# Rotary embedding: the sine products on VectorE in place of GpSimd

## The chip, the cores and the metric

The kernel runs on the eight cores of one Trainium2 chip. Each core works on its own part of the frames, and the cores exchange nothing. A time is in device microseconds (us) and is that of the slowest of the eight cores. TensorE does the matrix products, VectorE, ScalarE and GpSimd the elementwise work, and SyncE (SP) starts nearly all of the transfers.

## What is computed

One layer of a streaming encoder on a sequence of 1024 frames of width 1024, in float32: RMSNorm, one input projection that yields queries, keys, values and gates for two groups of heads, rotary positions on all queries and keys, two kinds of attention, gates, an output projection, the residual and a last RMSNorm. Cut to what matters here:

```
def apply_rope(x, cos, sin):
    ...
    x1, x2 = jnp.split(xf, 2, axis=-1)
    rot = jnp.concatenate([-x2, x1], axis=-1)
    return (xf * c + rot * s).astype(x.dtype)
...
q_a = apply_rope(q_a.reshape(B, S, SWA_HEADS, HEAD_DIM), cos, sin)
k_a = apply_rope(k_a.reshape(B, S, SWA_KV_HEADS, HEAD_DIM), cos, sin)
q_b = apply_rope(q_b.reshape(B, S, DIFF_HEADS, 2, HEAD_DIM), cos, sin)
k_b = apply_rope(k_b.reshape(B, S, DIFF_HEADS, 2, HEAD_DIM), cos, sin)
```

A rotary step is therefore two products, one with a cosine table and one, with the halves of each head swapped, with a sine table whose first half has its sign turned, and one sum.

## The kernel before

Each core has 128 frames of its own (two chunks of 64) and needs the group B keys of all 1024 frames, which it computes itself in eight tiles of 128 frames, ("kb", 0) to ("kb", 7). Its queries are one tile for each group, ("qb", 0) and ("qa", 0), and the keys of the sliding window are two small tiles, ("ka", 0) and ("ka", 1). These twelve tiles are the list ROPES, and each goes through one rotary step. The first ten are 128 frames by 512 columns, the last two 128 by 128.

All matrix products are made from operands that are split into a high and a low part. For each piece of a weight or of the input (512 KB), a transfer brings it to one of the five slots of `raw`, ScalarE writes the high part (L793), and VectorE the low part, the difference (L991, L994). TensorE multiplies three combinations of the parts.

The order of the work on every engine is one list, PLAN, written out by hand. Each engine walks the list and picks the steps that are its own, so the order in a queue is that of the list, and an engine that waits holds all that is behind it. Four kinds of entry make a rotary step:

- ("rope", which): ScalarE evacuates the projection from PSUM to `rope_raw` with the row's inverse root as scale (L793). Then VectorE multiplies it with the cosine table into `rope_cos` (L1012), and GpSimd multiplies the swapped halves with the sine table into `rope_sin`, in two products of 128x256 (L1226). For the two small tiles these are 128x64.
- ("sum", which): VectorE adds both (L1023), waiting for rope_cos_ok and rope_sin_ok.
- ("turn", which): TensorE waits for the sum (rope_ok) and transposes the tile (L657, or L653 for the small ones).
- ("turned", which): ScalarE and VectorE evacuate the transposed tile into its high part (L793) and low part (L1028).

All three buffers hold two tiles. A step r may begin once the sum of step r - 2 is done, and VectorE's cosine product also waits until TensorE has transposed tile r - 2, since the sum is written over `rope_cos`.

Around the change the plan has, for the middle tiles (`n` counts from 0 to 4):

```
plan += [("rope", ROPES[n + 2]), ("turned", ROPES[n]), ("square", n + 4), ("sum", ROPES[n + 2]), ("split", coming[n])]
plan += [("keys", t, half, half + KD // 2), ("turn", ROPES[n + 1])]
```

So TensorE alternates between half of a key tile (twelve products) and one set of transposes, while VectorE does a cosine product, a low part of a transposed tile, a sum and a split. Step 9, ("qb", 0), has its sum behind one more split. The step of ("qa", 0) stands between the first maximum (L1060 to L1066) and the first normalisation of the scores (L1071 to L1078, the scaled folds `comb`), and those of the ("ka") tiles stand in front of the third maximum.

GpSimd has little else to do: the inverse roots of the row norms (L1193, L1194), two clearings, two gates and the remainders of the attention weights of the first two heads (L509). It is the inverse roots that ScalarE's evacuations wait for.

Of the kernel before, what the change touches and what calls it, by code (L numbers as in the profile page):

```python
# [20 lines left out]
ALU = mybir.AluOpType  # L21
# [4 lines left out]
P = 128  # L26
S = 1024
D = 1024
HD = 64
# [3 lines left out]
HALF = 512  # L33
# [9 lines left out]
FREQS = HD // 2  # L43
# [3 lines left out]
OWN, WIN = NS, NS + 1  # L47
# [6 lines left out]
ROPE_NO = {r: n for n, r in enumerate(ROPES)}  # L54
# [132 lines left out]
def build(nc, pieces, norm_w, cos_t, sin_t, mask_t, wmask_t, sinks, lam_t, subln_w, final_w, x_own, out):  # L187
    with ExitStack() as ctx:
# [8 lines left out]
        sin = keep("sin", [P, N_ROWS, 2, FREQS])  # L197
# [41 lines left out]
        with ExitStack() as middle:  # L239
# [3 lines left out]
            rope_raw = keep("rope_raw", [P, 2, HALF], F32, middle)  # L243
            rope_cos = keep("rope_cos", [P, 2, HALF], F32, middle)
            rope_sin = keep("rope_sin", [P, 2, HALF], F32, middle)
# [40 lines left out]
        table_in = sem("table_in")  # L286
# [11 lines left out]
        evac_ok = sem("evac_ok")  # L298
        rope_cos_ok = sem("rope_cos_ok")
        rope_sin_ok = sem("rope_sin_ok")  # L300
        rope_ok = sem("rope_ok")
# [657 lines left out]
        def _(dve):  # L959
# [11 lines left out]
            for st in PLAN:  # L971
                if st == ("split", EARLY_PIECES[0]):
                    for n, (piece, first, last) in enumerate(EARLY):
# [3 lines left out]
                        if piece[0] in SCALED:  # L977
                            ins = nc.vector.scalar_tensor_tensor(out=lo[:, cols], in0=src, scalar=nw[:, k:k + 1],  # L978
                                                                 in1=hi[:, cols].bitcast(F32), op0=ALU.mult, op1=ALU.subtract)
                        else:  # L980
                            ins = nc.vector.tensor_tensor(lo[:, cols], src, hi[:, cols].bitcast(F32), ALU.subtract)
                        ins.then_inc(early_lo, 1)
                if st[0] == "split" and st[1] not in POOL_LO and st[1] not in EARLY_PIECES:
                    piece = st[1]
                    n = NUMBER[piece]
                    src = raw[:, n % RAW_SLOTS, :]
                    dve.wait_ge(hi_ok, hi_count(piece))
                    hi, lo = parts_of(piece)
                    if piece[0] in SCALED:
                        for cols, k in scaled_runs(piece):  # L990
                            ins = nc.vector.scalar_tensor_tensor(out=lo[:, cols], in0=src[:, cols], scalar=nw[:, k:k + 1],  # L991
                                                                 in1=hi[:, cols].bitcast(F32), op0=ALU.mult, op1=ALU.subtract)
# [3 lines left out]
                if st[0] == "rope":  # L996
                    which = st[1]
                    r = ROPE_NO[which]
                    t = which[1] if which[0] == "kb" else OWN if which[0] in ("qb", "qa") else WIN + which[1]
                    width = P if which[0] == "ka" else HALF  # L1000
                    pairs = 2 * width // HD
                    if r == 0:
                        dve.wait_ge(table_in, 32)
                    dve.wait_ge(evac_ok, r + 1)
                    if r >= 2 and ROPES[r - 2][0] in ("qb", "kb"):

                        dve.wait_ge(turn_ok, turns.index(ROPES[r - 2]) + 1)
                    if r >= 2:
                        dve.wait_ge(rope_ok, r - 1)
                    table = cos[:, t, :].unsqueeze(1).broadcast_to([P, pairs, FREQS])  # L1010
                    by_cos = rope_cos[:, r % 2, 0:width]
                    nc.vector.tensor_tensor(by_cos.rearrange("p (g f) -> p g f", f=FREQS),  # L1012
                                            rope_raw[:, r % 2, 0:width].rearrange("p (g f) -> p g f", f=FREQS), table,
                                            ALU.mult).then_inc(rope_cos_ok, 1)
                if st[0] == "sum":
                    which = st[1]
                    r = ROPE_NO[which]
                    width = P if which[0] == "ka" else HALF
                    by_cos = rope_cos[:, r % 2, 0:width]
                    dve.wait_ge(rope_cos_ok, r + 1)  # L1020
                    dve.wait_ge(rope_sin_ok, r + 1)
                    dst = by_cos if which[0] in ("qb", "kb") else q_a[:] if which[0] == "qa" else k_a[:, which[1], :]
                    nc.vector.tensor_tensor(dst, by_cos, rope_sin[:, r % 2, 0:width], ALU.add).then_inc(rope_ok, 1)  # L1023
                if st[0] == "turned":
                    which = st[1]
# [157 lines left out]
        def _(pool):  # L1183
# [16 lines left out]
            for st in PLAN:  # L1200
# [6 lines left out]
                if st[0] == "square":  # L1207
                    t = st[1]
                    pool.wait_ge(square_ok, rows_count(t))
                    inverse_root(rstd[:, t:t + 1], ms[:, t:t + 1], ss[:, t:t + 1], 1.0 / D, NORM_EPS, rstd_ok)  # L1210
                if st[0] == "rope":
                    which = st[1]
                    r = ROPE_NO[which]
                    t = which[1] if which[0] == "kb" else OWN if which[0] in ("qb", "qa") else WIN + which[1]
                    width = P if which[0] == "ka" else HALF
                    heads = width // HD
                    if r == 0:
                        pool.wait_ge(table_in, 32)
                    pool.wait_ge(evac_ok, r + 1)
                    if r >= 2:  # L1220
                        pool.wait_ge(rope_ok, r - 1)
                    src = rope_raw[:, r % 2, 0:width].rearrange("p (h m f) -> p h m f", m=2, f=FREQS)
                    dst = rope_sin[:, r % 2, 0:width].rearrange("p (h m f) -> p h m f", m=2, f=FREQS)
                    for m in range(2):
                        table = sin[:, t, m, :].unsqueeze(1).broadcast_to([P, heads, FREQS])
                        ins = nc.gpsimd.tensor_tensor(dst[:, :, m, :], src[:, :, 1 - m, :], table, ALU.mult)  # L1226
                    ins.then_inc(rope_sin_ok, 1)
                if st[0] == "zero":

                    pool.wait_ge(proj_ok, NS // 2)  # L1230
# [135 lines left out]
```

## Time and profile before

| what | value |
|---|---|
| median of three runs | 193.08 us (192.99 to 194.99) |
| profiled execution, its own time | 193.68 us |
| its span, from the first to the last instruction on the slowest core (core 4) | 191.9 us |
| spans of the eight cores | 179.2 to 191.9 us |
| TensorE busy on core 4 | 179.8 us, 94% of the span |
| VectorE busy on core 4 | 132.8 us, 69% |
| ScalarE busy on core 4 | 113.6 us, 59% |
| GpSimd busy on core 4 | 51.9 us, 27% |

The profile shows one execution. The busy share of an engine is a mean over stages with different limits. Times in the trace count from the start of a core's span. Consecutive instructions of one engine overlap a little, so the start of the next says more about a queue than a duration does. A bracket behind an instruction in a timeline is the idle time of its engine in front of it and what ended that.

### The profile page before, as it was taken

The numbers are of one execution on the slowest core, as the hardware profiler recorded it, in microseconds if no ns is written. First come the engines' busy times: TensorE is split into PE (matmuls) and PEld (weight loads), VectorE is DVE, ScalarE is ACT, GpSimd is POOL, SyncE is SP. The second block draws the span as 40 slices with busy tenths as digits, with TensorE's granted clock in tenths as the row PEclk, the third lists the DMA queues.
The fourth block names the chain that finished last, engine by engine and source line by source line (L and its number), as shares of the span: only waits on it lengthen the run. The fifth ranks groups of instructions, "written<-read, shape, count | busy, mean of one in ns | idle before, by whom it ended". The sixth has DMA issues, their size and how long they took to land.

```text
span 191.9 us, 2554 instructions; the slowest of 8 cores (179.2 to 191.9 us)
## 1 busy us (share of the span) xinstructions
PE 179.8 (94%) x894; PEld 156.7 (82%) x894; DVE 132.8 (69%) x223; ACT 113.6 (59%) x207; POOL 51.9 (27%) x71
## 2 busy tenths in 40 slices
PE   6999999939999999999999999999999999999970
PEld 6778888728888888788989889989899889999760
DVE  0567261446999986977989998796748348687361
ACT  4475570588987567653977392586556039375131
POOL 1000013089899326003660270124100000002101
PEclk9988888867888888888888888888888888889996
DMA  6899947788477969778564903006353700991002
GB/s 123 251 325 296 335 135 269 279 238 301 123 260 253 283 208 305 203 282 286 130 207 111 325 5 111 0 2 222 110 218 120 298 22 7 266 315 73 0 0 109
DMA packets 11533, 35.53 MB, mean 185 GB/s; under 512 B 1792, under 2 KB 2560, under 8 KB 11520
## 3 DMA queue, kind: packets, MB, share of 16 engines
q1 hardware_dynamic: 11232, 35.16, 56.8%
q10 hardware_dynamic: 288, 0.20, 0.3%
q8 instruction: 7, 0.11, 0.2%
q14 instruction: 6, 0.05, 0.1%
HBM read 34.83 MB, written 0.52 MB: 184 GB/s over the span
## 4 chain that ended last, share of the span: by engine, by line
PE 71%; DMA 13%; DVE 5%; ACT 3%; POOL 2%; issue 1%; SPq 1%; POOLq 0%; DVEq 0%
PE ps L716 20%; DMA raw<-in_pieces 13%; PE ps L562 13%; PE ps L570 10%; PE ps L681 7%; PE ps L672 5%; PE ps L776 4%; PE ps L733 4%; PE ps L657 3%; PE ps L627 2%; SPq L530 1%; ACT x_first L793 1%; DVE comb L1078 1%; PE ps L693 1%; POOL rope_sin L1226 1%
## 5 line engine op out<-in xcount | busy, mean ns | idle before, releaser
L570 PE MATMUL ps<-wkb,x_second 128*128 128x512 f32 x96 | 28.1, 450 | 0.3 <-DVE x_second L991 0.3
L1226 POOL TENSOR_TENSOR rope_sin<-rope_raw,sin 128x256 f32<-128x256 f32 (+1 forms) x24 | 22.5, 962 | 18.9 <-ACT rope_raw L793 18.9
L570 PE MATMUL ps<-wkb,x_first 128*128 128x512 f32 x96 | 25.8, 435 | 0.3 <-DVE x_first L978 0.2
L570 PEld LDWEIGHTS ps<-wkb,x_first 128*128 128x128 f32 x96 | 20.7, 218 | 5.2 <-DVE x_first L978 1.1
L570 PEld LDWEIGHTS ps<-wkb,x_second 128*128 128x128 f32 x96 | 21.0, 225 | 4.6 <-DVE x_second L991 0.8
L994 DVE TENSOR_TENSOR ring_a<-raw,ring_a 128x1024 fp32r<-128x1024 f32 x19 | 23.4, 1249 | 1.1 <-ACT ring_a L793 1.1
L562 PE MATMUL ps<-ring_a,xw 128*128 128x512 f32 x72 | 20.4, 440 | 0.0
L793 ACT ACTIVATE ring_a<-raw 128x1024 fp32r<-128x1024 f32 x19 | 19.5, 1049 | 0.6 <-DMA raw<-in_pieces 0.6
L716 PE MATMUL ps<-at,ring_a 128*128 128x512 f32 (+1 forms) x96 | 19.9, 370 | 0.0
L716 PE MATMUL ps<-at,ring_b 128*128 128x512 f32 (+1 forms) x96 | 19.8, 371 | 0.0
L716 PEld LDWEIGHTS ps<-at,ring_a 128*128 128x128 f32 x96 | 17.3, 218 | 2.2
L716 PEld LDWEIGHTS ps<-at,ring_b 128*128 128x128 f32 x96 | 17.2, 220 | 2.1
L562 PEld LDWEIGHTS ps<-ring_a,xw 128*128 128x128 f32 x72 | 15.3, 219 | 2.8
L994 DVE TENSOR_TENSOR ring_b<-raw,ring_b 128x1024 fp32r<-128x1024 f32 x13 | 15.5, 1220 | 2.0 <-ACT ring_b L793 1.8
L793 ACT ACTIVATE ring_b<-raw 128x1024 fp32r<-128x1024 f32 x13 | 13.3, 1053 | 3.2 <-DMA raw<-in_pieces 3.2
L681 PEld LDWEIGHTS ps<-comb,prob 128*128 128x128 f32 x96 | 13.2, 223 | 0.6 <-DVE comb L1078 0.5
L681 PE MATMUL ps<-comb,prob 128*128 128x64 f32 x96 | 13.3, 305 | 0.3 <-DVE comb L1078 0.3
L793 ACT ACTIVATE ahT<-ps 128x512 fp32r<-128x512 f32 x8 | 4.7, 593 | 13.7 <-PE ps L716 13.6
L1193 POOL TENSOR_SCALAR o_ms<-o_ss 128x2 f32<-128x2 f32 x2 | 0.7, 344 | 41.2 <-ACT junk L937 41.2
L835 ACT ACTIVATE raw<-raw 128x1024 f32<-128x1024 f32 x11 | 11.6, 1054 | 0.0
L1119 DVE TENSOR_TENSOR ahT<-ps,ahT 128x512 fp32r<-128x512 f32 x8 | 5.5, 689 | 8.3 <-ACT ahT L793 8.3
L882 ACT ACTIVATE prob<-ps,mx 128x1024 f32<-128x1024 f32 (+1 forms) x8 | 7.1, 898 | 6.4 <-DVE mx L1066 6.4
(145 smaller groups left out, 311.4 us busy)
## 6 DMA issues: line engine op xcount, KB each, us to landing
raw<-in_pieces SPq DMA_DIRECT2D x59, 512.0 KB, 5.3
raw<-in_pieces SPq DMA_DIRECT2D x7, 256.0 KB, 6.6
x_mine<-in_x_own SPq DMA_DIRECT2D x1, 512.0 KB, 7.3
fin_w<-in_final_w SPq DMA_DIRECT2D x1, 512.0 KB, 8.1
sin<-in_sin SPq DMA_DIRECT2D x1, 352.0 KB, 8.2
out<-yw SPq DMA_DIRECT2D x1, 320.0 KB, 2.5
raw<-in_pieces SPq DMA_DIRECT2D x2, 128.0 KB, 3.6
out<-yw ACTq DMA_DIRECT2D x1, 192.0 KB, 2.8
```

The source lines that it names most:

```text
L562: mm = pe.matmul(ps[:, OWN_BANK[kind], :], own_rows(a, k), w, start=(k == 0 and n == 0), stop=(k == KD - 1 and n == 2))
L570: mm = pe.matmul(ps[:, KEY_BANK[t], :], x[:, a, k, (t % 4) * P:(t % 4 + 1) * P], wkb[:, b, k, :], start=(k == 0 and n == 0), stop=(k == KD ...
L672: mm = pe.matmul(dst[:, c:c + HALF], qbd[:, a, h, level, :], kT[:, b, h, c:c + HALF], start=(n == 0), stop=(n == 2))
L681: mm = pe.matmul(dst[:, t * HD:(t + 1) * HD], prob[:, h % 2, first + t * P:first + (t + 1) * P], comb[:, h % 2, level, :], start=True, sto ...
L716: mm = pe.matmul(dst, hi_lo[a][:, t * P:(t + 1) * P], weights, start=(t == 0 and n == 0), stop=(t == NS - 1 and n == 2))
L733: mm = pe.matmul(pair_out(h // 2)[:, h % 2, 0:parts, :], ahT[:, dt % 2, a, h * P:(h + 1) * P], weights[:, 0:parts, first:first + P], start ...
L776: mm = pe.matmul(ps[:, bank, 0:last - first], mixT[:, a, k, :], hi_lo[b][:, first:last], start=(k == 0 and n == 0), stop=(k == KD - 1 and ...
L793: return nc.scalar.activation(out_, in_, ACT.Copy, scale=scale)
L835: nc.scalar.activation(src, src, ACT.Square, accum_out=ss[:, t:t + 1]).then_inc(square_ok, 1)
L882: ins = nc.scalar.activation(prob[:, b, first:first + KEYS_OF[level]], src, ACT.Exp, scale=SCALE, bias=mx[:, b, bias:bias + 1], accum_out= ...
L994: ins = nc.vector.tensor_tensor(lo, src, hi.bitcast(F32), ALU.subtract)
L1226: ins = nc.gpsimd.tensor_tensor(dst[:, :, m, :], src[:, :, 1 - m, :], table, ALU.mult)
```

## The change

The two sine products of each rotary step are made by VectorE, right behind the cosine product, in place of GpSimd. The names, the order of the plan, the tables and the semaphore that counts the products stay. GpSimd's waits for the table, the evacuation and the earlier sum go with its products; VectorE has them already in front of its cosine product.

```
                     nc.vector.tensor_tensor(by_cos.rearrange("p (g f) -> p g f", f=FREQS),
                                             rope_raw[:, r % 2, 0:width].rearrange("p (g f) -> p g f", f=FREQS), table,
                                             ALU.mult).then_inc(rope_cos_ok, 1)
+                    src = rope_raw[:, r % 2, 0:width].rearrange("p (h m f) -> p h m f", m=2, f=FREQS)
+                    dst = rope_sin[:, r % 2, 0:width].rearrange("p (h m f) -> p h m f", m=2, f=FREQS)
+                    for m in range(2):
+                        swapped = sin[:, t, m, :].unsqueeze(1).broadcast_to([P, width // HD, FREQS])
+                        ins = nc.vector.tensor_tensor(dst[:, :, m, :], src[:, :, 1 - m, :], swapped, ALU.mult)
+                    ins.then_inc(rope_sin_ok, 1)
...
-                if st[0] == "rope":
-                    which = st[1]
-                    r = ROPE_NO[which]
...
-                    if r == 0:
-                        pool.wait_ge(table_in, 32)
-                    pool.wait_ge(evac_ok, r + 1)
-                    if r >= 2:
-                        pool.wait_ge(rope_ok, r - 1)
-                    src = rope_raw[:, r % 2, 0:width].rearrange("p (h m f) -> p h m f", m=2, f=FREQS)
-                    dst = rope_sin[:, r % 2, 0:width].rearrange("p (h m f) -> p h m f", m=2, f=FREQS)
-                    for m in range(2):
-                        table = sin[:, t, m, :].unsqueeze(1).broadcast_to([P, heads, FREQS])
-                        ins = nc.gpsimd.tensor_tensor(dst[:, :, m, :], src[:, :, 1 - m, :], table, ALU.mult)
-                    ins.then_inc(rope_sin_ok, 1)
```

## Rows read from the trace of the kernel before

**Rows 1.** The list of cores: span and mean granted TensorE clock.
```profile
core 4: 191.9 us, clock 0.829
...
core 6: 191.2 us, clock 0.933
...
die 0 (median of its cores): 184.2 us, clock 0.960
```

**Rows 2.** Chain that ended last, core 4: start, length (us), what.
```profile
39.45 1.75 POOL rope_sin L1226 x2
...
41.29 0.72 DVE rope_cos L1023
```

**Rows 3.** The line L1226 on core 4: shortest, median, longest in ns.
```profile
L1226 POOL TENSOR_TENSOR rope_sin<-rope_raw,sin x24: 322/894/2966, 39.4 to 111.5; 128x256 f32<-128x256 f32 x20, 128x64 f32<-128x64 f32 x4
```

**Rows 4.** Groups by line and shape, core 4: busy us, mean ns, idle before.
```profile
L1226 POOL TENSOR_TENSOR rope_sin<-rope_raw,sin 128x256 f32<-128x256 f32 x20 | 21.4, 1089 | 18.9 <-ACT rope_raw L793 18.9
...
L1023 DVE TENSOR_TENSOR rope_cos<-rope_cos,rope_sin 128x512 f32<-128x512 f32 x9 | 6.3, 697 | 5.2 <-POOL rope_sin L1226 5.0
...
L509 DVE TENSOR_TENSOR at<-at_raw,at 128x256 fp32r<-128x256 f32 x2 | 0.8, 420 | 0.0
...
L1012 DVE TENSOR_TENSOR rope_cos<-rope_raw,cos 128x128 f32<-128x128 f32 x2 | 0.5, 286 | 0.0
```

**Rows 5.** Timeline of VectorE on core 4: start, length (us), instruction, idle before.
```profile
39.23 0.69 DVE L1012 TENSOR_TENSOR rope_cos<-rope_raw,cos 128x512 f32<-128x512 f32 x1 [1.27 <-ACT rope_raw L793]
...
46.69 0.71 DVE L1023 TENSOR_TENSOR rope_cos<-rope_cos,rope_sin 128x512 f32<-128x512 f32 x1 [0.79 <-POOL rope_sin L1226]
...
62.20 0.71 DVE L1023 TENSOR_TENSOR rope_cos<-rope_cos,rope_sin 128x512 f32<-128x512 f32 x1
...
68.30 0.69 DVE L1023 TENSOR_TENSOR rope_cos<-rope_cos,rope_sin 128x512 f32<-128x512 f32 x1 [0.80 <-POOL rope_sin L1226]
...
76.63 0.69 DVE L1023 TENSOR_TENSOR rope_cos<-rope_cos,rope_sin 128x512 f32<-128x512 f32 x1 [0.70 <-POOL rope_sin L1226]
...
79.51 1.52 DVE L1028 TENSOR_TENSOR qbd<-ps,qbd 64x256 fp32r<-64x256 f32 x4
...
91.15 0.17 DVE L1071 RECIPROCAL rinv<-rsum 128x2 f32<-128x2 f32 x1 [1.31 <-ACT prob L882]
...
111.66 1.46 DVE L1078 TENSOR_SCALAR comb<-fold,rinv 128x64 f32<-128x64 f32 x2
```

**Rows 6.** Timeline of TensorE on core 4, same columns.
```profile
42.05 1.11 PE L657 MATMUL ps<-ident,rope_cos 128*128 128x128 f32 x4 [3.15 <-DVE rope_cos L1023]
42.82 4.19 PE L570 MATMUL ps<-wkb,x_second 128*128 128x512 f32 x12
...
47.27 3.42 PE L570 MATMUL ps<-wkb,x_second 128*128 128x512 f32 x12
...
65.23 0.70 PE L657 MATMUL ps<-ident,rope_cos 128*128 128x128 f32 x4
...
70.49 0.70 PE L657 MATMUL ps<-ident,rope_cos 128*128 128x128 f32 x4
...
77.38 0.75 PE L657 MATMUL ps<-ident,rope_cos 128*128 128x128 f32 x4
...
113.92 3.31 PE L681 MATMUL ps<-comb,prob 128*128 128x64 f32 x24
```

**Rows 7.** Timeline of VectorE on core 6: the cosine product of the seventh step.
```profile
63.10 1.23 DVE L1012 TENSOR_TENSOR rope_cos<-rope_raw,cos 128x512 f32<-128x512 f32 x1
```

**Rows 8.** Timeline of TensorE on core 6: the transposes of the ninth step.
```profile
77.54 0.66 PE L657 MATMUL ps<-ident,rope_cos 128*128 128x128 f32 x4 [0.70 <-DVE rope_cos L1023]
```

**Rows 9.** Timeline of TensorE on core 5: the first transposes and what follows.
```profile
39.70 0.75 PE L657 MATMUL ps<-ident,rope_cos 128*128 128x128 f32 x4 [2.01 <-DVE rope_cos L1023]
40.18 4.73 PE L570 MATMUL ps<-wkb,x_second 128*128 128x512 f32 x12
```

**Rows 10.** Busy times of core 4 in one stretch; PEclk is the granted clock.
```profile
42.00:50.00 8.00, 7.95 (x31) 6.69 (x32) 5.83 (x10) 6.92 (x15) 7.57 (x12) 0.70 0.69 223
```

More of the change, by code:

```diff
@@ L1210, in _ @@
                     inverse_root(rstd[:, t:t + 1], ms[:, t:t + 1], ss[:, t:t + 1], 1.0 / D, NORM_EPS, rstd_ok)
-                if st[0] == "rope":
-                    which = st[1]
-                    r = ROPE_NO[which]
-                    t = which[1] if which[0] == "kb" else OWN if which[0] in ("qb", "qa") else WIN + which[1]
-                    width = P if which[0] == "ka" else HALF
-                    heads = width // HD
-                    if r == 0:
-                        pool.wait_ge(table_in, 32)
-                    pool.wait_ge(evac_ok, r + 1)
-                    if r >= 2:
-                        pool.wait_ge(rope_ok, r - 1)
-                    src = rope_raw[:, r % 2, 0:width].rearrange("p (h m f) -> p h m f", m=2, f=FREQS)
-                    dst = rope_sin[:, r % 2, 0:width].rearrange("p (h m f) -> p h m f", m=2, f=FREQS)
-                    for m in range(2):
-                        table = sin[:, t, m, :].unsqueeze(1).broadcast_to([P, heads, FREQS])
-                        ins = nc.gpsimd.tensor_tensor(dst[:, :, m, :], src[:, :, 1 - m, :], table, ALU.mult)
-                    ins.then_inc(rope_sin_ok, 1)
                 if st[0] == "zero":
```

## The prediction

> **What bounds the kernel now.** Read the list of cores first. The time is that of the slowest of eight, and they are not alike: core 4 is last with 191.9 us at a mean granted clock of 0.829, core 6 is done 0.7 us before it with 0.933, and the median of the first die is 184.2 us at 0.960 [rows 1]. So two kinds of core have to be followed, one whose TensorE runs at a lowered clock and one at full clock that lost time in other ways.
>
> Then the chain of waits of core 4 between 36 and 126 us, the stretch of all twelve rotary steps, and TensorE's timeline beside it. One place matters: 3.15 us of idle time in front of the first transposes (L657), which want the first sum cos + sin from VectorE [rows 6]. The chain passes through it: the two sine products on GpSimd (L1226), 1.75 us, then VectorE's sum, 0.72 us, then TensorE [rows 2]. After 42 us the chain of core 4 is nearly all TensorE. What a rotary step costs there is hidden, and the question is how well.
>
> On core 6 TensorE's timeline says something else: it waits for the sum again, 0.70 us in front of the transposes at 77.54 us [rows 8]. A core at full clock finishes its matmuls sooner and comes to stand at VectorE's queue.
>
> **What the change removes.** GpSimd loses 20 products of 128x256 and 4 of 128x64, 20 x 1.089 [rows 4] + 4 x 0.32, the shortest of the line [rows 3] = 23.1 us. GpSimd sets the end nowhere in this stretch except where a sum waits for it: those waits come to 5.0 us on VectorE in this execution [rows 4]. No DMA and no issue moves, and SP's queue is not passed.
>
> **What it adds.** The same 24 products go into VectorE's queue right behind the cosine product (L1012). Their price is not in the trace, and the nearest rows bound it: a cosine product of 128x512 took 0.69 us [rows 5] and the 128x128 form 0.286 [rows 4], and a difference of two SBUF tensors of 128x256 has 0.420 [rows 4]. That last one is the same size and the same memory, so I take 0.42 for one alone. In a queue instructions overlap a little: four of 64x256 end after 1.52 us [rows 5], so with 0.42 for the last (1.52 - 0.42) / 3 = 0.37 apart. A pair thus holds the queue for 0.74 us, and ten pairs for 7.4. By the rows on both sides it is between 0.5 us (two of 0.286, 0.05 of overlap each) and 1.2 (two of 0.69 that start 0.60 apart, below); the form stands between them and the value in the middle is from its own size. The four small ones are below the 128x128 form: under 4 x 0.286 = 1.1, I take 0.6. Together 8.0 us.
>
> **The first rotary step, in the open.** VectorE starts the cosine product at 39.23 [rows 5]. A sum of that size holds the queue for about 0.6 (the sum at 46.69 and, without a pause, the splits at 47.32 [rows 5]). So: first sine 39.83, second 40.20, its end 40.62, sum 40.65, and with the sum's 0.72 [rows 2] the transposes start near 41.40 in place of 42.05 [rows 6]. Gain 0.65 us on core 4, on any core alike, since the first step has nothing beside it. It costs nothing to the next: the first sum loses a wait of 1.4 us (39.23 + 0.69 to 41.29 [rows 2, 5]), the second repeats the first and the third has 0.79 [rows 5], 3.5 of the 5.0 us together, for 3 x 0.74 = 2.2 us of new work, so VectorE leaves the third step about 1.2 us ahead.
>
> **Steps four to nine, core 4.** Here VectorE does a rotary step and a split per turn of TensorE (3.42 us for twelve matmuls [rows 6], then the transposes), and the 0.74 add up. What counts is the distance from the end of a sum to its transposes: 62.20 + 0.71 against 65.23, 68.30 + 0.69 against 70.49, 76.63 + 0.69 against 77.38 [rows 5, 6], so 2.3, 1.5 and 0.06 us. At the seventh sum, four more pairs are in the queue, 3.0 us, less the 1.2 in hand and less about 0.8 for a cosine product that no longer takes 1.23 (the like of it is shown on core 6 [rows 7]) and for pauses in front of sums: 1.0 late, 63.9, against transposes that now want it at 64.6. At the eighth: the pause of 0.80 in front of the sum [rows 5] takes up the 0.74: 69.3 against 69.8. The ninth had waited 0.70 for GpSimd [rows 5]: 76.4 against 76.7. All three are in time by 0.3 to 0.7 us, so the price on core 4 is nothing. If that cover were gone, each step would put its excess on TensorE.
>
> **The last three steps, core 4.** The sine of ("qa", 0) stands in front of the first reciprocal, which waited 1.31 us for ScalarE [rows 5]; 0.74 fits. The two ("ka") steps stand in front of the third maximum and delay it by 0.6; what follows ends in the scaled folds at 111.66 + 1.46 = 113.12, for which TensorE comes at 113.92 [rows 5, 6]. 0.8 of room takes 0.6. Those folds took 1.46 because GpSimd was reading SBUF beside them, and with GpSimd's small sine products gone its work there ends 4 x 0.32 = 1.3 sooner, which is on the good side.
>
> Sum for core 4: -0.65 + 0 + 0 = 191.9 - 0.65 = 191.3 us of span. The profiled execution itself took 193.68 us, 1.8 more than that span; the median of the runs shown is 193.08, and from it the sum gives 192.4.
>
> **Steps four to nine, a core at full clock.** VectorE on core 6 has few pauses to give between the fourth and the eighth sum, as TensorE asks sooner. The same walk: 1.4 us ahead after the third sum, five more pairs to the eighth sum, +3.7, the slow cosine product of 1.23 [rows 7] back to 0.68, and some 0.5 of small pauses: the eighth comes 1.2 us later than now, and the ninth too. TensorE stands there already (0.70 at 77.54 [rows 8]), so all of it is on the path: core 6 ends at about 191.2 + 1.2 = 192.4.
>
> What two engines do to each other on SBUF enters both walks. The rows: a cosine product took 1.23 us beside two sine products of GpSimd where its like took 0.69 [rows 5, 7], and GpSimd's products have a median of 0.89 and a longest of 2.97 [rows 3]; VectorE was held seldom, GpSimd often. The Trainium skill, "SBUF — State Buffer", on the shared port pair, says that a VectorE instruction with two SBUF inputs and a GpSimd instruction that reads SBUF exclude each other for the whole instruction, and that who issues first wins. By it each of the twenty products could hold VectorE for up to a GpSimd instruction, and moving them would free far more than I count, 20 x 0.89 = 18 us at the most; the trace bears out the exclusion but not that VectorE pays for it. I keep to the 0.55 that the row shows.
>
> **Rivals.**
> First, the core at full clock takes over the end. It needs 0.6 us or more of added time on a core that finishes within a microsecond of the slowest, as core 6 does. Time: 192.4 of span against 191.9, so 193.6 from the median, and up to 194.3 where such a core was last already (193.1 + 1.2), or 194.9 if the small pauses give nothing back. For it: rows 8; against it: the median of the first die has 7.7 us to spare [rows 1].
>
> Second, slower: VectorE becomes the bound of the middle on every core. The place is the ninth sum in front of L657 at 77.38; the point is a pair that holds the queue for more than about 0.8 us, where the 0.3 of room on core 4 is used up by the six pairs from the fourth to the ninth step. At the upper bound, 1.2 us a pair, that is 6 x 0.46 - 0.3 = 2.5 us: 192.4 + 2.5 = 194.9 on core 4, and 6 x 0.46 = 2.8 more than the first rival on a core like core 6, 196.4.
>
> Third, faster by more than the open gain: behind the pause in front of the first transposes, the next twelve matmuls took 4.19 us against 3.42 for the twelve behind them, and the transposes 1.11 against 0.70 [rows 6]; the granted clock of the stretch is 0.70 on core 4 [rows 10], below its mean. If a pause of 2.5 in place of 3.15 us kept the clock, 0.77 + 0.41 = 1.2 us more would be gained: 191.2. Against it: on core 5 a pause of 2.01 was followed by twelve matmuls in 4.73 [rows 9].
>
> Fourth, that it does less than it says: the first sum waits for something else, such as the evacuation or the table. The trace names GpSimd as the releaser [rows 2], so I give it little; it would give 193.1, with nothing gained and nothing lost.
>
> **How the numbers follow.** A core at lowered clock stays last and gains 0.65: 192.4, 0.50. A core at full clock takes over, 193.3 to 194.9: 0.25. Nothing moves, 193.1: 0.07. VectorE bounds the middle: 194.9 to 196.4, 0.11. The clock is kept or GpSimd's absence frees more: 191.2 and below, 0.07. The range that holds eight in ten goes from 191.5, some 0.9 below the forecast for the part of the third rival, to 195.0 at the edge of the second. About 1% (1.9 us) is what a measurement of this kernel can tell from no change. Faster by more than that: the third rival's lower part, 0.07. Slower: the second and the top of the first, 0.14. Within: 0.79.
>
> **What would show it.** In the changed kernel's trace: no product of GpSimd between 39 and 112 us except the small roots and two remainders; VectorE's sine products near 0.42 and 0.22 us; the first transposes 0.6 to 0.7 us sooner after the first evacuation; on cores at lowered clock no new wait in front of L657; on those at full clock waits in front of L657 grown by about 1.2 us in all at 60 to 78 us. I am wrong if a pair takes over 0.8 us, if a core at lowered clock waits for sums, or if the clock after the first pause changes.

## The result and the profile after

The changed kernel took 188.53 us (median of five runs, 188.00 to 194.29) against 194.99 for the kernel before in the same comparison (five runs, 192.99 to 196.09). The ratio is 0.9735, with a 95% interval of 0.9693 to 0.9778: faster by 2.2 to 3.1%. Two later comparisons, on two chips, gave 0.976 [0.963, 0.989] and 0.992 [0.986, 0.997]: sooner each time, by an amount that the three leave open between about 1 and 3%. The forecast was 192.4 us, no change by this measurement, with 7% for faster. It was wrong.

The ratios leave out slow runs, in which one die runs longer at a lower clock or the time is over 1.5% above the kernel's fastest, so that the first rests on three runs of the changed kernel. In the profiled execution before, cores 4 and 5 had a mean granted clock of 0.829 and 0.831; after, no core was as low (188.0 us, span 186.2). So below, cores at full clock are compared with each other: those with a mean granted clock above 0.9. Where all eight cores were above it, the slowest took 192.6 ± 0.4 us before (28 of the 70 executions whose cores are on record) and 189.0 ± 0.3 us after (12), 1.8% less.

The list of cores after answers to [rows 1]:

```profile
core 2: 181.2 us, clock 0.974
core 3: 180.8 us, clock 0.961
...
core 5: 186.2 us, clock 0.935
...
die 0 (median of its cores): 182.1 us, clock 0.969
die 1 (median of its cores): 180.5 us, clock 0.962
```

Even in one execution with no lowered core the spans run from 178.7 to 186.2 us, and span and clock mostly go together: core 5 is last and has the lowest clock, core 6 is first and has the highest, and over the 410 cores at full clock of the kernel before the correlation of the two is -0.90. Before, core 2 took 189.8 us at 0.933 beside core 7's 179.2 at 0.984, as did core 6 in [rows 1]. A core at full clock has stretches in which TensorE is at its lower level (1.2 in place of 2.4 GHz), and which cores have them differs from run to run. So a cause is looked for twice here, in the traces and in the mean span over many cores.

**The first rotary step.** VectorE's timeline after, core 3, answers to the first of [rows 5] and to [rows 2]; start, length, instruction, idle time in front:

```profile
37.25 0.69 DVE L1012 TENSOR_TENSOR rope_cos<-rope_raw,cos 128x512 f32<-128x512 f32 x1 [1.27 <-ACT rope_raw L793]
37.86 0.75 DVE L1019 TENSOR_TENSOR rope_sin<-rope_raw,sin 128x256 f32<-128x256 f32 x2
38.72 0.69 DVE L1029 TENSOR_TENSOR rope_cos<-rope_cos,rope_sin 128x512 f32<-128x512 f32 x1
```

Cosine, sine pair and sum follow each other; the pair takes 0.75 us from its start to its end and the pause for GpSimd is gone. TensorE's timeline of the same core, after, with the first, eighth and ninth transposes (they answer to [rows 6, 8]):

```profile
35.06 1.65 PE L570 MATMUL ps<-wkb,x_second 128*128 128x512 f32 x6 [1.56 <-DVE x_second L991]
39.46 0.66 PE L657 MATMUL ps<-ident,rope_cos 128*128 128x128 f32 x4 [2.75 <-DVE rope_cos L1029]
...
64.95 0.66 PE L657 MATMUL ps<-ident,rope_cos 128*128 128x128 f32 x4
71.97 0.66 PE L657 MATMUL ps<-ident,rope_cos 128*128 128x128 f32 x4 [0.84 <-DVE rope_cos L1029]
```

and core 3 before:

```profile
37.07 2.93 PE L570 MATMUL ps<-wkb,x_second 128*128 128x512 f32 x6 [3.96 <-DVE x_second L991]
42.08 0.66 PE L657 MATMUL ps<-ident,rope_cos 128*128 128x128 f32 x4 [2.08 <-DVE rope_cos L1023]
...
68.87 0.66 PE L657 MATMUL ps<-ident,rope_cos 128*128 128x128 f32 x4 [1.05 <-DVE rope_cos L1023]
75.75 0.66 PE L657 MATMUL ps<-ident,rope_cos 128*128 128x128 f32 x4 [0.71 <-DVE rope_cos L1023]
```

From the start of the last group of matmuls (L570), which both steps follow, to the transposes it is 42.08 - 37.07 = 5.01 us before and 39.46 - 35.06 = 4.40 after. Counted from the first cosine product it is 2.82 or 2.83 us on all 14 cores at full clock of before and e1_before, and 2.21 or 2.22 on all 24 of after, e2_after and e12_after. From the first to the ninth transposes it is 33.67 and 32.51 on core 3: no growth, though VectorE took over eight pairs in between. The means of the same 14 and 24 cores are 33.2 ± 0.1 and 32.7 ± 0.1.

**The middle.** VectorE's groups by shape from 40 to 95 us, core 3 before, with mean ns of one and the idle time in front (they answer to [rows 4, 7]):

```profile
L994 DVE TENSOR_TENSOR ring_a<-raw,ring_a 128x1024 fp32r<-128x1024 f32 x9 | 11.4, 1275 | 0.9 <-ACT ring_a L793 0.9
L1012 DVE TENSOR_TENSOR rope_cos<-rope_raw,cos 128x512 f32<-128x512 f32 x9 | 6.7, 742 | 0.0
L1023 DVE TENSOR_TENSOR rope_cos<-rope_cos,rope_sin 128x512 f32<-128x512 f32 x9 | 6.3, 696 | 3.8 <-POOL rope_sin L1226 3.5
L991 DVE SCALAR_TENSOR_TENSOR xw<-raw,nw,xw 128x256 fp32r<-128x256 f32 x8 | 5.3, 715 | 0.0
```

and core 3 after:

```profile
L994 DVE TENSOR_TENSOR ring_a<-raw,ring_a 128x1024 fp32r<-128x1024 f32 x11 | 13.2, 1218 | 0.0
L1019 DVE TENSOR_TENSOR rope_sin<-rope_raw,sin 128x256 f32<-128x256 f32 x18 | 6.8, 418 | 0.0
L1012 DVE TENSOR_TENSOR rope_cos<-rope_raw,cos 128x512 f32<-128x512 f32 x9 | 6.2, 684 | 0.0
L1029 DVE TENSOR_TENSOR rope_cos<-rope_cos,rope_sin 128x512 f32<-128x512 f32 x8 | 5.5, 682 | 0.1
L991 DVE SCALAR_TENSOR_TENSOR xw<-raw,nw,xw 128x256 fp32r<-128x256 f32 x8 | 3.3, 478 | 0.2 <-ACT xw L793 0.2
```

The sine products cost 418 ns each. VectorE gets back 8 x 0.237 = 1.9 us in the xw splits, 9 x 0.058 = 0.5 in the cosine products, 9 x 0.057 = 0.5 in the ring_a splits, and 3.5 of waiting for GpSimd: 6.4 us for the 18 x 0.418 = 7.5 us that it takes on there. The 3.5 us lie in front of the first three sums (1.36, 1.39 and 0.78). The 0.9 us in front of a ring_a split before is a wait for ScalarE; it comes just ahead of the eighth sum and goes into the 1.05 us of the eighth transposes.

**Behind the last scores.** Here TensorE's clock comes in. GpSimd's timeline of core 2 before: the clearing of qabd, the four small sine products of ("ka", 0) and ("ka", 1), the remainder (L509) of head 1:

```profile
105.24 1.81 POOL L1248 MEMSET qabd<- 128x2048 f32 x1 [10.46 <-PE ps L672]
107.01 1.16 POOL L1226 TENSOR_TENSOR rope_sin<-rope_raw,sin 128x64 f32<-128x64 f32 x4
108.12 1.97 POOL L509 TENSOR_TENSOR at<-at_raw,at 128x512 fp32r<-128x512 f32 x2
```

VectorE on the same core meanwhile makes the maxima of heads 2 and 3 (each ends with L1066) and the normalisation of head 2:

```profile
105.28 1.79 DVE L1066 TENSOR_SCALAR mx<-mx 128x2 f32<-128x2 f32 x1
...
109.15 0.28 DVE L1066 TENSOR_SCALAR mx<-mx 128x2 f32<-128x2 f32 x1
...
109.53 0.58 DVE L1074 TENSOR_SCALAR rinv<-rinv,lam_side 128x2 f32<-128x2 f32 x1
110.15 0.42 DVE L1078 TENSOR_SCALAR comb<-fold,rinv 128x64 f32<-128x64 f32 x2
```

and TensorE:

```profile
110.62 3.02 PE L681 MATMUL ps<-comb,prob 128*128 128x64 f32 x24 [0.88 <-DVE comb L1078]
113.44 0.64 PE L653 MATMUL ps<-ident,k_a 128*128 128x128 f32 x2
113.87 5.22 PE L681 MATMUL ps<-comb,prob 128*128 128x64 f32 x24
```

Two numbers per partition take 1.79 us in L1066 beside the clearing, and 0.28 in the next L1066 and 0.58 in L1074 beside the remainder; the folds of head 2 end late, TensorE stands 0.88 us in front of L681, and then the next 24 matmuls of the same form take 5.22 us in place of some 2.9: the granted clock from 113 to 124 us is 0.53 on this core. The same three views of core 2 after, GpSimd first:

```profile
103.83 1.81 POOL L1237 MEMSET qabd<- 128x2048 f32 x1 [7.25 <-PE ps L672]
105.60 1.99 POOL L509 TENSOR_TENSOR at<-at_raw,at 128x512 fp32r<-128x512 f32 x2
```

then VectorE, answering to the last of [rows 5]:

```profile
105.14 0.51 DVE L1072 TENSOR_SCALAR mx<-mx 128x2 f32<-128x2 f32 x1
...
107.74 0.17 DVE L1072 TENSOR_SCALAR mx<-mx 128x2 f32<-128x2 f32 x1
...
108.01 0.23 DVE L1080 TENSOR_SCALAR rinv<-rinv,lam_side 128x2 f32<-128x2 f32 x1
108.27 0.42 DVE L1084 TENSOR_SCALAR comb<-fold,rinv 128x64 f32<-128x64 f32 x2
```

and TensorE, answering to the last of [rows 6]:

```profile
108.74 2.89 PE L681 MATMUL ps<-comb,prob 128*128 128x64 f32 x24 [0.43 <-DVE comb L1084]
111.47 0.39 PE L653 MATMUL ps<-ident,k_a 128*128 128x128 f32 x2
111.69 2.89 PE L681 MATMUL ps<-comb,prob 128*128 128x64 f32 x24
```

Without the small products the remainder starts right behind the clearing, 1.16 us sooner, and is over by 107.6, before the last maximum and the factors of head 2 are made (L1072, L1080). Those two take 0.17 + 0.23 us in place of 0.28 + 0.58, 0.46 less, and the wait is 0.45 shorter. The hold by the clearing is no part of it: core 0 after has 1.72 us there and the same short wait, 0.45. So the wait halves and the clock stays, as the windows say (columns as in [rows 10]; the granted clock is the third number from the end). Core 2 before:

```profile
113.00:124.00 11.00, 11.00 (x51) 10.42 (x51) 6.60 (x14) 3.62 (x9) 0.63 (x1) 0.53 0.14 48
```

and core 2 after:

```profile
111.00:120.00 9.00, 8.85 (x63) 8.05 (x63) 8.45 (x19) 5.86 (x13) 1.39 (x2) 1.00 0.19 59
```

### The profile page after: what moved, and what is told of

It is laid out like the page before. It is cut to its first block, busy times and chain, and to the rows that moved or that the text cites. A ratio compares the mean times of both kernels' runs of the same rounds, so it can differ in the third digit from the quotient of the medians.

```text
span 186.2 us, 2543 instructions; the slowest of 8 cores (178.7 to 186.2 us)
## 1 busy us (share of the span) xinstructions
PE 165.8 (89%) x894; PEld 141.6 (76%) x894; DVE 136.7 (73%) x247; ACT 113.1 (61%) x207; POOL 32.4 (17%) x47
## 4 chain that ended last, share of the span: by engine, by line
PE 44%; DVE 20%; DMA 19%; ACT 7%; issue 4%; SPq 3%; POOL 1%; POOLq 0%; ACTq 0%; DVEq 0%
DMA raw<-in_pieces 19%; PE ps L716 11%; PE ps L570 10%; PE ps L681 5%; PE ps L776 4%; PE ps L672 3%; PE ps L562 3%; DVE ring_b L994 3%; PE ps L733 2%; PE ps L657 2%; SPq L537 1%; DVE comb L1084 1%; DVE ring_a L994 1%; DVE xw L994 1%; ACT ring_b L793 1%
## 5 line engine op out<-in xcount | busy, mean ns | idle before, releaser
L570 PE MATMUL ps<-wkb,x_second 128*128 128x512 f32 x96 | 27.7, 444 | 5.4 <-DVE x_second L991 5.4
L570 PEld LDWEIGHTS ps<-wkb,x_second 128*128 128x128 f32 x96 | 20.0, 215 | 10.0 <-DVE x_second L991 5.8
L570 PE MATMUL ps<-wkb,x_first 128*128 128x512 f32 x96 | 22.8, 394 | 1.0 <-DVE x_first L978 0.9
L570 PEld LDWEIGHTS ps<-wkb,x_first 128*128 128x128 f32 x96 | 17.7, 188 | 5.9 <-DVE x_first L978 2.1
L562 PE MATMUL ps<-ring_a,xw 128*128 128x512 f32 x72 | 17.9, 397 | 0.0
L716 PE MATMUL ps<-at,ring_a 128*128 128x512 f32 (+1 forms) x96 | 17.5, 337 | 0.0
L716 PE MATMUL ps<-at,ring_b 128*128 128x512 f32 (+1 forms) x96 | 17.5, 339 | 0.0
L716 PEld LDWEIGHTS ps<-at,ring_a 128*128 128x128 f32 x96 | 15.0, 188 | 2.1
L991 DVE SCALAR_TENSOR_TENSOR x_second<-raw,nw,x_second 128x512 fp32r<-128x512 f32 x8 | 5.6, 749 | 12.2 <-ACT x_second L793 12.2
L681 PE MATMUL ps<-comb,prob 128*128 128x64 f32 x96 | 12.5, 292 | 2.1 <-DVE comb L1084 2.1
L681 PEld LDWEIGHTS ps<-comb,prob 128*128 128x128 f32 x96 | 12.1, 207 | 2.5 <-DVE comb L1084 2.5
L1199 POOL TENSOR_SCALAR ms<-ss 128x1 f32<-128x1 f32 x11 | 6.3, 569 | 42.7 <-ACT raw L835 42.5
L672 PE MATMUL ps<-kT,qbd 128*128 128x512 f32 x36 | 10.9, 463 | 0.0
L793 ACT ACTIVATE x_second<-raw,nw 128x512 fp32r<-128x512 f32 x8 | 5.2, 714 | 9.1 <-DMA raw<-in_pieces 9.0
```

The source lines that it names most:

```text
L562: mm = pe.matmul(ps[:, OWN_BANK[kind], :], own_rows(a, k), w, start=(k == 0 and n == 0), stop=(k == KD - 1 and n == 2))
L570: mm = pe.matmul(ps[:, KEY_BANK[t], :], x[:, a, k, (t % 4) * P:(t % 4 + 1) * P], wkb[:, b, k, :], start=(k == 0 and n == 0), stop=(k == KD ...
L672: mm = pe.matmul(dst[:, c:c + HALF], qbd[:, a, h, level, :], kT[:, b, h, c:c + HALF], start=(n == 0), stop=(n == 2))
L681: mm = pe.matmul(dst[:, t * HD:(t + 1) * HD], prob[:, h % 2, first + t * P:first + (t + 1) * P], comb[:, h % 2, level, :], start=True, sto ...
L716: mm = pe.matmul(dst, hi_lo[a][:, t * P:(t + 1) * P], weights, start=(t == 0 and n == 0), stop=(t == NS - 1 and n == 2))
L793: return nc.scalar.activation(out_, in_, ACT.Copy, scale=scale)
```

## The experiments

The theory after reading both traces: the small products delay GpSimd's queue, which holds VectorE's folds, TensorE waits at L681, and some cores then lose their clock. The rivals: the rotary steps in the middle give the time, through what VectorE gets back there; or the first step alone.

Here is what the experiments gave: the mean span of cores at full clock with its standard error, and their number. The last column is against the kernel before on the same chip; e1 to e4, e5 to e8, e9, and e10 to e12 have one chip each.

| kernel | cores | mean span, us | before there, us | difference, us |
|---|---|---|---|---|
| e1_before | 88 | 186.23 ± 0.37 | 186.10 ± 0.36 | +0.1 ± 0.5 |
| e2_after | 40 | 182.22 ± 0.48 | 186.10 | -3.9 ± 0.6 |
| e3_first3 | 54 | 184.93 ± 0.44 | 186.10 | -1.2 ± 0.6 |
| e4_idle | 34 | 189.81 ± 0.77 | 186.10 | +3.7 ± 0.9 |
| e5_ka_pool | 36 | 183.87 ± 0.68 | 185.37 ± 0.45 | -1.5 ± 0.8 |
| e6_ka_vec | 24 | 183.88 ± 0.45 | 185.37 | -1.5 ± 0.6 |
| e7_late | 44 | 180.72 ± 0.34 | 185.37 | -4.7 ± 0.6 |
| e8_mid | 50 | 186.19 ± 0.49 | 185.37 | +0.8 ± 0.7 |
| e9_hold1 | 54 | 183.90 ± 0.35 | 184.54 ± 0.45 | -0.6 ± 0.6 |
| e10_holds | 48 | 181.77 ± 0.30 | 186.19 ± 0.40 | -4.4 ± 0.5 |
| e11_late | 46 | 180.05 ± 0.35 | 186.19 | -6.1 ± 0.5 |
| e12_after | 48 | 183.23 ± 0.45 | 186.19 | -3.0 ± 0.6 |

**e1_before and e2_after: both kernels again.** No edit.

> The kernel before, unchanged, for the list of cores of each of its runs. Theory S (the two kernels were measured in different states of the chip: before with cores at 0.83 of the clock, after with none): some runs without such cores, near 189.5 to 190.5 us, and then the true gain is about 1.5 us. Theory C (VectorE was held by GpSimd's reads, and all cores at full clock gained 2.5% from it): undisturbed runs near 193 us, 4 to 5 us over those of the changed kernel.

> The changed kernel again. Theory S: near 188.3 us without slowed cores and 194 with them, and against undisturbed runs of before a ratio near 0.992. Theory C: 0.970 to 0.978 against undisturbed runs of before.

Measured: ratios 0.997 [0.986, 1.007] and 0.976 [0.963, 0.989]. What follows: a kernel against itself scatters by half a microsecond in the mean span, and the gain of the change is 3.9 us of it here. The mean granted clock of cores at full clock rises from 0.952 (410 cores of the kernel before, over all runs) to 0.964 (122 cores after, with e12_after). As an estimate, span times clock is 185.8 x 0.952 = 176.9 us of full-clock time before and 182.7 x 0.964 = 176.1 after: 0.8 us is work and waits, the rest of the 3.1 is clock.

**e3_first3: the sine products on VectorE in the first three steps alone.**

```
+                    if r < 3:
...
-                    dve.wait_ge(rope_sin_ok, r + 1)
+                    dve.wait_ge(rope_sin_v, r + 1) if r < 3 else dve.wait_ge(rope_sin_ok, r - 2)
-                if st[0] == "rope":
+                if st[0] == "rope" and ROPE_NO[st[1]] >= 3:
```

> Sine products on VectorE for the first three rotary steps only, the other nine on GpSimd. If the gain is the open wait in front of the first transposes, all of it stays: as the changed kernel within 0.3 us. If it is VectorE being held by GpSimd's reads later on (the splits of xw at 0.65 us each in place of 0.42, the cosine product at 1.23), only 0.6 us of it stays: 1 us or more over the changed kernel, with the xw splits at about 0.65 us again.

Measured: -1.2 ± 0.6 us, ratio 0.987 [0.975, 0.998]. What follows: the first steps give about what was forecast for them (0.65) and not the result.

**e4_idle: the change, and GpSimd goes on making 24 products.** They are products of the sine table with itself in place of the rotary ones, into a buffer that nobody reads.

```
+                if st[0] == "rope":
...
+                    dst = idle[:, 0:width // 2].rearrange("p (h f) -> p h f", f=FREQS)
+                    for m in range(2):
+                        table = sin[:, t, m, :].unsqueeze(1).broadcast_to([P, heads, FREQS])
+                        link(nc.gpsimd.tensor_tensor(dst, table, table, ALU.mult))
```

> The changed kernel, and GpSimd still makes 24 products of the same sizes from the sine table into a buffer nobody reads, each waiting for the one before. Output unchanged. If holding VectorE is what the removal of GpSimd's products saved: 1 to 3 us over the changed kernel, xw splits at 0.6 us or more. If the waits for GpSimd's result were the cost: within 0.4 us of the changed kernel, though the row sums of GpSimd come later.

Measured: +3.7 ± 0.9 us against before, 7.6 ± 0.9 against e2_after; ratio to before 1.036 [1.023, 1.048]. VectorE's groups from 40 to 95 us, core 0 of e4_idle (at lowered clock):

```profile
L1020 DVE TENSOR_TENSOR rope_sin<-rope_raw,sin 128x256 f32<-128x256 f32 x20 | 12.1, 645 | 0.0
...
L992 DVE SCALAR_TENSOR_TENSOR xw<-raw,nw,xw 128x256 fp32r<-128x256 f32 x8 | 4.8, 652 | 0.0
```

A sine product takes 645 ns beside GpSimd's products and 418 without them, an xw split 652 and 478; on cores 2, 3 and 6, at full clock, it is 567 to 580 and 606 to 608. What follows: GpSimd's reads of SBUF hold VectorE by an amount that counts; a pair at 1.1 to 1.3 us would have been the second rival of the prediction. The 7.6 us are not all of this kind: in front of L681 of head 2 the six cores at full clock wait 1.27 to 1.29 us, and four of them lose the clock behind it. The Trainium skill, "SBUF — State Buffer", on the shared port pair, says that a VectorE instruction with two SBUF inputs and a GpSimd instruction that reads SBUF exclude each other for the whole instruction. These rows agree, and VectorE does pay its part.

**e5_ka_pool and e6_ka_vec: the four small products alone.** e5_ka_pool is the change with the two "ka" steps left on GpSimd; e6_ka_vec is the kernel before with these two steps alone on VectorE (ON_VECTOR = [10, 11]). VectorE's products count on a semaphore of their own, rope_sin_v, here and in e3_first3.

```
+ON_VECTOR = [0, 1, 2, 3, 4, 5, 6, 7, 8, 9]
...
+                    if r in ON_VECTOR:
...
...
+                if st[0] == "rope" and ROPE_NO[st[1]] not in ON_VECTOR:
```

> The changed kernel, but the four small sine products of the two window key tiles stay on GpSimd. Theory K (a good part of the gain is the granted clock: the small products stand on GpSimd between its clearing and its remainder, which then holds VectorE's scaled folds, TensorE waits 0.9 us for them and its clock falls for some 10 us, 5 us of full speed lost, on one core in five): cores at full clock 1 us later in the mean than in the changed kernel (182.4), some of them with a low stretch behind 110 us, a wait of about 0.9 us in front of L681. Theory Q (all the gain is VectorE's queue at 42 to 78 us): within 0.3 us of the changed kernel.

> The kernel before, but the four small sine products of the window key tiles on VectorE. Theory K: cores at full clock 1 to 1.5 us sooner in the mean than before (186.1), none with a low stretch between 110 and 130 us. Theory Q: within 0.3 us of before.

Measured: e5_ka_pool -1.5 ± 0.8 us, where the whole change has -3.0 to -3.9 on other chips; e6_ka_vec -1.5 ± 0.6 us. Its ratio is 1.018 [1.001, 1.036], as in all its runs the last core was one at lowered clock, while in the three runs of before that it is set against no core was. At full clock the mean granted clock is 0.963 against 0.954 before, and span times clock stays at 177 us: what e6_ka_vec gains is clock. Core 2 of e5_ka_pool, TensorE:

```profile
112.16 3.50 PE L685 MATMUL ps<-comb,prob 128*128 128x64 f32 x24 [0.92 <-DVE comb L1092]
115.45 0.63 PE L657 MATMUL ps<-ident,k_a 128*128 128x128 f32 x2
115.88 5.22 PE L685 MATMUL ps<-comb,prob 128*128 128x64 f32 x24
```

Core 6 of e6_ka_vec, TensorE:

```profile
107.70 2.89 PE L685 MATMUL ps<-comb,prob 128*128 128x64 f32 x24 [0.43 <-DVE comb L1092]
110.43 0.39 PE L657 MATMUL ps<-ident,k_a 128*128 128x128 f32 x2
110.65 2.88 PE L685 MATMUL ps<-comb,prob 128*128 128x64 f32 x24
```

The wait and the low clock come and go with the four small products alone, 1.16 us of GpSimd's time. What follows: about half of the gain hangs on them, and within the errors the four alone give what the 20 large ones alone give.

**e8_mid: steps 4 to 10 of the twelve alone on VectorE** (ON_VECTOR = [3, ..., 9], the first three and the small ones on GpSimd).

> Sine products on VectorE for the fourth to the tenth step only; the first three and the two small steps stay on GpSimd. The forecast had these seven steps cost a core at full clock 1.2 us. If so: cores at full clock 1 us or more later than before (186.1). Theory Q: about 1 us sooner than before, as the splits of xw and the cosine product are no longer held (0.48 us each in place of 0.71).

Measured: +0.8 ± 0.7 us. Three of its eight profiled cores have the 5.22 us at L685. The time can be told neither from zero nor from the 1.2 us of the forecast. The trace can: from the first to the ninth transposes it is 33.3 ± 0.1 us on its eight cores and 33.2 ± 0.1 before. What follows: the middle alone gives no time and takes none; the rival that the gain comes from there falls.

**e7_late: the change, and GpSimd's remainders of heads 0 and 1 wait for VectorE's folds of the next head.** Head 0's remainder held the folds of head 1 in the same way, in both kernels.

```
                     h = st[1]
+                    pool.wait_ge(comb_ok, h + 2)
                     turned_rest(pool, nc.gpsimd, h)
```

> The changed kernel, with GpSimd's remainders of the attention weights of the first two heads held back until VectorE has written the scaled folds of the next head. If GpSimd's reads hold the folds (2.05 us for the two of head 1 in place of 0.42) and the wait of about 2 us in front of the weights' products makes the clock fall at 96 to 103 us, then that wait shrinks to 0.5 us, the low stretch there is rare, and cores at full clock end 2 to 4 us sooner than in the changed kernel. If the remainder is then late for the second head's evacuation: no gain or a loss of up to 1 us.

Measured: 186.68 us (median), ratio 0.962 [0.947, 0.977]; -4.7 ± 0.6 us. It beats the kernel before; the change is set beside it on one chip in e11_late below.

**e9_hold1: the kernel before, and that wait for head 1 alone** (`if h == 1: pool.wait_ge(comb_ok, 3)`).

> The kernel before, all sine products on GpSimd, with one wait more: GpSimd starts the remainder of head 1 (L509) only when VectorE has made the scaled folds of head 1's successor, head 2's. If the core loses its clock at 113 to 125 us because GpSimd's clearing, small products and that remainder hold VectorE's folds of head 2 and so TensorE at L681 (0.9 us of wait), then without the remainder beside them the folds of head 2 are short (0.4 us in place of 1 to 2), that wait falls under 0.4 us, no profiled core shows the low clock there, and the cores at full clock end 1.5 to 2.5 us sooner than before (near 184 in place of 186). If the small products themselves on GpSimd are what costs, or if the clock falls for a reason that has nothing to do with this wait, the cores at full clock stay within 0.5 us of before.

Measured: ratio 1.002 [0.996, 1.009], and here the last core was one at lowered clock in all 14 runs and in 16 of the 17 beside them; on cores at full clock -0.6 ± 0.6 us, less than the 1.5 to 2.5 expected. All four profiled cores at full clock have 0.43 us or nothing in front of L681 of head 2 and no low clock behind it; at L681 of head 1 they still wait 1.6 to 2.1 us and three lose clock. What follows: the wait is made as expected, the time is open by this run, hence the next three on one chip.

**e10_holds, e11_late, e12_after: the kernel before with both waits, the change with both waits, the change.**

> The kernel before, every sine product on GpSimd, with both remainders on GpSimd (L509 of heads 0 and 1) held back until VectorE has made the scaled folds that they used to slow. If the gain of the change is that GpSimd no longer holds VectorE's folds in front of L681, so that TensorE keeps its clock behind them, then these two waits alone give the cores at full clock 3 to 4 us against before on the same chip and leave them 0.7 to 1.5 us behind the kernel of e11_late, of which 0.65 is the first rotary step. If the gain is the time that VectorE no longer loses in the rotary steps, the waits give no more than 2 us (what the first fold's low clock costs) and e11_late stays 3 us ahead.

> The same kernel as e7_late, on the chip of e10_holds and e12_after, to compare with them: cores at full clock 1.5 to 2 us ahead of e12_after by either theory, 4 to 5 ahead of before.

> The changed kernel, unchanged, on the same chip: cores at full clock 3 to 4 us ahead of before by either theory.

Measured: ratios 0.977 [0.972, 0.982], 0.972 [0.964, 0.979] and 0.992 [0.986, 0.997]. The kernel before with all its sine products still on GpSimd, and two waits more, gains 4.4 us a core, more than the change with its 3.0. But the waits clear the place in front of head 1's products too, which the change leaves as it is, so the 4.4 us are not the size of what the change does by that way. Span times clock is 177.2 us in e10_holds and 176.1 in e11_late: by that estimate the waits give clock alone. What the move gives once the waits are there is 181.77 - 180.05 = 1.7 ± 0.5 us, a little over the 0.7 to 1.5 expected. TensorE at the first of the two places, core 5 of e12_after:

```profile
97.71 5.38 PE L681 MATMUL ps<-comb,prob 128*128 128x64 f32 x24 [2.17 <-DVE comb L1084]
102.85 6.67 PE L672 MATMUL ps<-kT,qbd 128*128 128x512 f32 x18
```

and core 5 of e11_late:

```profile
93.56 2.89 PE L681 MATMUL ps<-comb,prob 128*128 128x64 f32 x24 [0.55 <-DVE comb L1084]
96.26 2.31 PE L672 MATMUL ps<-kT,qbd 128*128 128x512 f32 x9
99.73 2.35 PE L672 MATMUL ps<-kT,qbd 128*128 128x512 f32 x9 [1.16 <-DVE at_raw L1095]
```

The wait of 2.17 us shrinks to 0.55, a new one of 1.16 appears behind half of the scores, and still the same matmuls are done sooner, since none runs at the lower clock.

Over all profiled cores at full clock, e4_idle aside, the picture at L681 of head 2 is this. Where the small products are on GpSimd and nothing holds the remainder back (before, e1, e3, e5, e8), 35 of 38 cores wait 0.88 to 0.93 us and 11 of them lose the clock behind it. Where the products are moved or the remainder held (after, e2, e6, e7, e9 to e12), 56 of 56 wait 0.56 us or less and none loses it. At the first place, in front of head 1's products, 21 of 24 cores of after, e2 and e12 lose clock at 93 to 109 us, 26 of the 38 of before, e1, e3, e5 and e8 do, and none of the 24 of e7, e10 and e11. Added up over these stretches the change loses more there, 3.0 ± 0.3 us of full-speed time a core against 2.0 ± 0.3, while it saves 1.5 ± 0.4 at the second. Over the whole span the 14 profiled cores of before and e1 lose 7.7 ± 0.9 us and the 24 after 7.8 ± 0.6. So the traces show the change at work in the rotary steps and at the second place, but not the whole rise of the mean clock that all runs together have; both are small samples, and e1's profiled execution was the fastest of its 14.

## Why the prediction was wrong

- **The price of the products** was right: 0.42 us each forecast and 0.418 measured. A pair holds the queue for 0.67 us (core 3 after, from its start to that of the next instruction, as at 46.07 and 46.74) in place of 0.74; two small ones take 0.35.
- **The first rotary step** was right: -0.65 forecast, 5.01 - 4.40 = 0.61 in the trace.
- **Steps four to nine on a core at lowered clock** were priced at nothing. The sum does not give that: 1.0 us late at the seventh, + 0.74 - 0.80 at the eighth is 0.9 late, 69.9 against the 69.8 at which the transposes want it, and the ninth later still. No profiled execution of the changed kernel has such a core. In the list of cores they went from 192.1 (150 cores) to 190.9 ± 0.5 (14 cores, first two comparisons): 1.2 sooner for 0.65 forecast, too few to tell the two apart.
- **Steps four to nine on a core at full clock** failed in sign: the eighth sum was to come 1.2 us later. Counted from the first cosine product it came at 28.3 ± 0.1 us before and 27.1 ± 0.1 after (14 and 24 cores), 1.2 us sooner. The lead after the third sum was right: 1.4 forecast, (46.71 - 39.26) - (43.28 - 37.25) = 1.4 on core 3. The term that was mis-sized is what VectorE gets back for being held, 0.55 us from one cosine product: eight xw splits between the third and the fifth sum alone give back 1.9 us, and the five pairs cost 3.4 in place of 3.7. "VectorE was held seldom" came from one line and was not checked on the others.
- **The last three steps, priced at nothing**, is the step that decided. The prediction saw GpSimd's remainder hold the folds and noted that it would end 1.3 us sooner (1.16 measured), "on the good side". It followed core 4, where TensorE comes late at lowered clock and does not wait. On cores at full clock it stood 0.88 to 0.93 us at that place. That wait was in the trace of before, and what it cost was more than itself: 5.22 us for 24 matmuls that take 2.9. A stretch loses 11 x (1 - 0.53) = 5.2 us of full-speed time, by the window of core 2; as 11 of 38 cores have one, that is 1.5 us a core on average, and 0.88 - 0.43 = 0.45 for the wait: 2.0 as an estimate. e6_ka_vec measured 1.5, and e5_ka_pool, without it, lacks 1.5 to 2.4 of the gain that the change has on other chips.
- **Which core ends the run** was the second cause: core 4 was followed as the decider because it was last in the one execution shown. In executions without a lowered core, 28 of the 70 of before, the last one is a core at full clock that has lost clock in some stretches, and of those the change removes the ones behind L681 of head 2.
- The third rival, a clock that is kept, named the right kind of gain at the wrong place, the first pause, and had 0.07 as its chance.

What stays open: where the rest of the rise in clock comes from, as the traces put only part of it at L681 of head 2; the parts measured alone (e3, e6, e8: -1.2, -1.5, +0.8) sum to -1.9 ± 1.1 against -3.0 to -3.9 for the whole, which is no contradiction but not a proof that nothing else adds; why only some cores lose the clock after the same wait; and why e9_hold1 gave less time than its trace promised.

## What to carry to other kernels

Read the waits on several cores, one of each kind, before pricing a stretch at nothing, and look at what TensorE's clock does behind a wait: here a wait of 0.9 us was followed by 5 us of lost speed on one core in three. Work moved off an engine matters through what then moves up in that engine's queue, and four products of 0.3 us in a bad place were worth as much as twenty large ones. When a side effect carries the gain, cause it directly: two waits on GpSimd gave more than the change, as they cleared two such places.

## What the runs showed of the hardware

- A VectorE instruction on two numbers per partition (L1066) took 1.79 us beside GpSimd's clearing of 128x2048, and 0.17 us alone. The clearing only writes to SBUF, and the instruction reads one tensor there.
- The two scaled folds of 128x64 took 2.04 us beside GpSimd's remainder (core 5 after) and 0.42 alone.
- Behind waits of 0.88 to 0.93 us at the same place TensorE kept its clock on 24 of 35 cores and lost it on 11. Behind waits of 0.56 and less there it was kept on all 56.
